# Softmax weights and the last merged chunk transposed by DMA instead of on TensorE, and the weights' product moved to a later slot

**Trace summary.** The page is one execution under the profiler, slowest core; times in us unless marked ns, Lnnn a source line. Parts: engine busy times, 40 slices in busy tenths (PEclk is TensorE's granted clock), DMA queues, the critical chain, the costliest instruction groups (busy, mean ns, idle before and its releaser), DMA issues.

```text
span 770.4 us, 10402 instructions
## 1 busy us (share of the span) xinstructions
PE 758.4 (98%) x3483; PEld 625.7 (81%) x3483; DVE 564.8 (73%) x1265; ACT 464.9 (60%) x697; POOL 122.1 (16%) x179
## 2 busy tenths in 40 slices
PE   8999999999999999999999999999999999999995
PEld 6888888888888888888888888888888888887884
DVE  5769847975895689479758956894798476966563
ACT  5686647656765675476657657764856663535441
POOL 6112011110101021101111120201021002512120
PEclk9999999999999999999999999999999999999998
DMA  9968767886788786778866786778676586798643
GB/s 254 241 170 219 205 163 214 193 217 179 184 209 198 192 208 181 199 192 197 212 174 203 200 217 170 203 188 215 174 213 182 181 222 182 217 331 268 190 153 109
DMA packets 225572, 154.44 MB, mean 200 GB/s; under 512 B 55408, under 2 KB 190576, under 8 KB 225392
## 3 DMA queue, kind: packets, MB, share of 16 engines
q1 hardware_dynamic: 225376, 153.53, 74.0%
q10 hardware_dynamic: 144, 0.26, 0.1%
HBM read 140.64 MB, written 2.11 MB: 185 GB/s over the span
## 4 chain that ended last, share of the span: by engine, by line
PE 95%; DMA 2%; issue 1%; DVE 1%; SPq 1%; ACT 0%; POOLq 0%; POOL 0%; DVEq 0%; ACTq 0%
PE pj L633 29%; PE pj L631 29%; PE pj L632 29%; DMA w_raw<-in_w_out_dram 1%; PE dn_ps L676 1%; PE pj L871 1%; PE pj L870 1%; PE pj L869 1%; DMA w_raw<-in_w_in_dram 1%; PE dn_ps L690 0%; PE dn_ps L685 0%; PE mo_ps L717 0%; PE dn_ps L677 0%; DVE w_lo L1169 0%; PE mo_ps L721 0%
## 5 line engine op out<-in xcount | busy, mean ns | idle before, releaser
L1169 DVE TENSOR_TENSOR w_lo<-w_raw,w_hi 128x1024 fp32r<-128x1024 f32 x251 | 312.6, 1250 | 138.1 <-ACT w_hi L885 137.1
L631 PE MATMUL pj<-w_hi,xt_hi 128*128 128x512 f32 x860 | 345.9, 402 | 1.2 <-DVE w_lo L1169 1.2
L633 PE MATMUL pj<-w_hi,xt_lo 128*128 128x512 f32 x860 | 336.6, 391 | 0.0
L632 PE MATMUL pj<-w_lo,xt_hi 128*128 128x512 f32 x860 | 335.8, 390 | 0.0
L885 ACT ACTIVATE w_hi<-w_raw 128x1024 fp32r<-128x1024 f32 x251 | 263.2, 1055 | 114.4 <-PE pj L633 88.3
L633 PEld LDWEIGHTS pj<-w_hi,xt_lo 128*128 128x128 f32 x860 | 161.4, 188 | 34.3
L631 PEld LDWEIGHTS pj<-w_hi,xt_hi 128*128 128x128 f32 x860 | 161.7, 188 | 33.5 <-issue 0.9
L632 PEld LDWEIGHTS pj<-w_lo,xt_hi 128*128 128x128 f32 x860 | 161.8, 188 | 31.4
L1356 DVE SCALAR_TENSOR_TENSOR xs<-lrep,xs 128x31 f32<-128x31 f32 (+30 forms) x496 | 88.9, 252 | 0.0
L550 POOL TENSOR_TENSOR xo<-v,own 128x128 f32<-128x128 f32 x16 | 13.6, 847 | 139.4 <-DVE v L1365 99.1
L1296 DVE SCALAR_TENSOR_TENSOR conv<-kk,hs,conv 128x255 f32<-128x255 f32 (+2 forms) x72 | 29.7, 480 | 0.0
(11 more groups left out here) (292 smaller groups left out, 760.6 us busy)
## 6 DMA issues: line engine op xcount, KB each, us to landing
w_raw<-in_w_in_dram SPq DMA_DIRECT2D x384, 256.0 KB, 3.3
w_raw<-in_w_out_dram SPq DMA_DIRECT2D x64, 256.0 KB, 4.0
w_raw<-in_w_branch_a_dram SPq DMA_DIRECT2D x32, 256.0 KB, 3.8
w_raw<-in_w_branch_b_dram SPq DMA_DIRECT2D x32, 256.0 KB, 3.7
gate<-in_x_dram SPq DMA_DIRECT2D x8, 256.0 KB, 5.2
gate<-in_x_dram SPq DMA_DIRECT2D x4, 512.0 KB, 7.7
gate<-in_final_norm_gain_dram SPq DMA_DIRECT2D x1, 1024.0 KB, 10.3
out_dram<-gate SPq DMA_DIRECT2D x4, 256.0 KB, 3.5
```

The costliest lines, as they stand in the source:

```text
L631: pe.matmul(bank[:, t, :], hi[:, k, tok], w_hi[:, slot, cs], start=(k == 0), stop=False)
L632: pe.matmul(bank[:, t, :], hi[:, k, tok], w_lo[:, slot, cs], start=False, stop=False)
L633: mm = pe.matmul(bank[:, t, :], lo[:, k, tok], w_hi[:, slot, cs], start=False, stop=(k == kt_all - 1))
L1169: dve.tensor_tensor(w_lo[:, slot, :], w_raw[:, slot, :], w_hi[:, slot, :].bitcast(F32), ALU.subtract).then_inc(lo_ready, 1)
```

**Old kernel.**

| what | value |
|---|---|
| median of the runs | 771.9 us |
| the profiled execution, its own time | 772.16 us |
| its span in the profile | 770.4 us |
| granted TensorE clock, mean | 0.997 |
| TensorE (PE) busy | 758.4 us, 98% of the span |
| VectorE (DVE) busy | 564.8 us, 73% |
| ScalarE (ACT) busy | 464.9 us, 60% |
| GpSimd (POOL) busy | 122.1 us, 16% |
| PE's share of the chain that ended last | 95% |
| DMA's share of that chain | 2% |
| DMA busy share and rate, 668 to 690 us | 0.93, 297 GB/s |

**Computes.**

```python
h = rms_norm(x, norm_gain)                       # x: 256 x 2048, f32
aq, ak, av, az, bqkv, bz, bbeta, balpha, gate_a, gate_b = split(h @ w_in)
# branch A, 8 heads of 128; with 256 tokens there is one block, so this is plain causal attention
lo = einsum('qd,kd->qk', q * 128 ** -0.5, k) - slope * dist        # masked to k <= q
p  = softmax(lo)                                 # the softmax weights, 256 x 256 per head
ya = (p @ v) * silu(az)
# branch B, 8 heads of 128: short conv + SiLU, gated delta rule, RMSNorm, * silu(bz)  -> yb
merged = sigmoid(gate_a) * (ya @ w_branch_a) + sigmoid(gate_b) * (yb @ w_branch_b)   # 256 x 2048
out = rms_norm(x + merged @ w_out, final_norm_gain)
```

**Modification.** For the first seven heads the softmax weights take the way of halves, DMA transpose and join, with the DMA issued behind the loads of unit 3 of the next head, the join in slot 47 and the product with v in slot 51, where the delta branch has a product too. The steps after it move to slots 53 and 60, and the DMA of that output from unit 6 to unit 9. The eighth head stays as it was. The fourth merged chunk goes by DMA like the other three, issued behind the loads of the output projection's eighth unit and ahead of x and the final gain.

```diff
-M_TURNED = [FIRST_B + BU * (c + 1) + 7 for c in range(NC - 1)]
+M_TURNED = [FIRST_B + BU * (c + 1) + 7 for c in range(NC)]
...
-J_YA, J_DN, J_YB, J_MO, J_BACK = 6, 14, 16, 22, 23
+J_P, J_YA, J_YA_LAST, J_DN, J_YB, J_MO, J_BACK = 3, 9, 6, 14, 16, 22, 23
...
-M_NAT, M_HALVES, M_JOIN, M_QK, M_EXP, M_PT, M_PV, M_YA, M_YT = 31, 33, 39, 40, 42, 44, 46, 48, 53
+M_NAT, M_HALVES, M_JOIN, M_QK, M_EXP = 31, 33, 39, 40, 42
+def late_slots(h):
+    return (44, 46, 48, 53) if h == H - 1 else (47, 51, 53, 60)
+def pya_count(h):
+    return min(2 * h + 2, 2 * H - 1)
...
+        p_halves = halves[:, :, :].rearrange("p e n -> p (e n)")[:, 0:6 * P]
...
+                if h and j == J_P:
+                    sp.wait_ge(pya_halves, pya_count(h - 1) - 1)
+                    sp.dma_start_transpose(turned[:, 0:6, :], p_halves).then_inc(pya_landed, 16)
                 if h and j == J_YA:
-                    sp.wait_ge(ya_halves, h)
-                    turn_y(ya_landed)
+                    sp.wait_ge(pya_halves, pya_count(h - 1))
+                    turn_y(pya_landed)
...
-                    sp.wait_ge(mT_done, 2)
+                    sp.wait_ge(m_apart, T * NC)
                     sp.dma_start(gate[:, NC:NC + NC // 2, :, :].rearrange("p c t n -> p (c t n)"),
...
-            for c in range(NC - 1):
+            for c in range(NC):
                 for t in range(T):
                     pool.wait_ge(merged, T * c + t + 1)
...
-                if s == M_PT:
+                if s == m_pt and h == H - 1:
                     pe.wait_ge(prob_ready, T * h + T)
...
+                            mo_step(s + SLOTS, h - 1)
...
-                    if c == 0 and j == 2:
-                        turn_merged_last()
...
+                    if h < H - 1:
+                        act.wait_ge(prob_ready, T * h + T)
+                        act.activation(p_halves.rearrange("p (e n) -> p e n", e=2), halves_of(prob[:, :]),
+                                       ACT.Copy).then_inc(pya_halves, 1)
+                m_pt, _, m_ya, m_yt = late_slots(h)
+                if s == m_pt and h < H - 1:
+                    act.wait_ge(pya_landed, 16 * (pya_count(h) - 1))
+                    joined(probT[:, :], turned[:, 0:6, :].rearrange("p (e b) n -> p e (b n)", e=2), pt_ready)
...
-                    if c < NC - 1:
-                        act.wait_ge(m_joined, 2 * c + half + 1)
-                    else:
-                        act.wait_ge(mT_done, half + 1)
+                    act.wait_ge(m_joined, 2 * c + half + 1)
```

More of the change, by code:

```diff
@@ L246, in build @@
         yb_hi_ready, yb_lo_ready = sem("yb_hi_ready"), sem("yb_lo_ready")
-        ya_halves, yb_halves, ya_landed, yb_landed = (sem(n) for n in ("ya_halves", "yb_halves", "ya_landed", "yb_landed"))
+        pya_halves, yb_halves, pya_landed, yb_landed = (sem(n) for n in (
+            "pya_halves", "yb_halves", "pya_landed", "yb_landed"))
         dn_halves_ready, mo_halves_ready, back_halves_ready = (sem(n) for n in (
@@ L260, in build @@
         m_apart, m_joined = sem("m_apart"), sem("m_joined")
-        mT_done, mT_hi_ready, mT_lo_ready = sem("mT_done"), sem("mT_hi_ready"), sem("mT_lo_ready")
+        mT_hi_ready, mT_lo_ready = sem("mT_hi_ready"), sem("mT_lo_ready")
         x_again = sem("x_again")
@@ L393, in _ @@
                 load(w_a, c * CH, j, FIRST_A + n)
-                if n == J_YA:
-                    sp.wait_ge(ya_halves, H)
-                    turn_y(ya_landed)
+                if n == J_YA_LAST:
+                    sp.wait_ge(pya_halves, pya_count(H - 1))
+                    turn_y(pya_landed)
             for c in range(0, NC):
@@ L717, in mo_step @@
                     pe.matmul(E[:, P:3 * P], moT[:, 0, P:2 * P], moT[:, 1, :], start=True, stop=True).then_inc(qk_done, 1)
-                if s == M_PT:
+                m_pt, m_pv, _, _ = late_slots(h)
+                if s == m_pt and h == H - 1:
                     pe.wait_ge(prob_ready, T * h + T)
@@ L722, in mo_step @@
                     mm.then_inc(pt_done, 1)
-                if s == M_PV:
+                if s == m_pv:
                     pe.wait_ge(pt_ready, h + 1)
@@ L819, in _ @@
                 unit(n % RING, FIRST_A + n, ya_hi, ya_lo, UK * j, pj[c % 2], H, free, between)
[L821 to L828, removed]
             for c in range(NC):
@@ L1007, in dn_step @@
                     act.wait_ge(yb_ready, T * h + T)
-                    act.wait_ge(ya_landed, 16 * h + 16)
+                    act.wait_ge(pya_landed, 16 * pya_count(h))
                     act.activation(halves[:, 0, :].rearrange("p (e n) -> p e n", e=2),
@@ L1050, in mo_step @@
                                    accum_out=mx[:, 3:4]).then_inc(prob_ready, 1)
-                if s == M_PT:
-                    act.wait_ge(pt_done, h + 1)
+                    if h < H - 1:
[6 more added lines that the diff above has]
+                    joined(probT[:, :], turned[:, 0:6, :].rearrange("p (e b) n -> p e (b n)", e=2), pt_ready)
+                if s == m_pt and h == H - 1:
+                    act.wait_ge(pt_done, 1)
                     act.activation(probT[:, :], C[:, 0:3 * P], ACT.Copy).then_inc(pt_ready, 1)
-                if s == M_YA:
+                if s == m_ya:
                     act.wait_ge(ya_ready, T * h + T)
@@ L1058, in mo_step @@
                     act.activation(halves[:, 0, :].rearrange("p (e n) -> p e n", e=2),
-                                   halves_of(ya[:, :, :].rearrange("p t n -> p (t n)")), ACT.Copy).then_inc(ya_halves, 1)
-                if s == M_YT:
-                    act.wait_ge(ya_landed, 16 * h + 16)
+                                   halves_of(ya[:, :, :].rearrange("p t n -> p (t n)")), ACT.Copy).then_inc(pya_halves, 1)
+                if s == m_yt:
+                    act.wait_ge(pya_landed, 16 * pya_count(h))
                     if not first:
@@ L1120, in merged_hi @@
                 for half in range(2):
-                    if c < NC - 1:
-                        act.wait_ge(m_joined, 2 * c + half + 1)
-                    else:
-                        act.wait_ge(mT_done, half + 1)
-                    m = (mT if c < NC - 1 else mo_ps)[:, half * CH:(half + 1) * CH]
+                    act.wait_ge(m_joined, 2 * c + half + 1)
+                    m = mT[:, half * CH:(half + 1) * CH]
                     act.activation(xt_hi[:, 4 * c + 2 * half:4 * c + 2 * half + 2, :].rearrange("p k t -> p (k t)"),
@@ L1418, in mo_step @@
                     dve.reciprocal(mx[:, 6:8], mx[:, 2:4]).then_inc(rsum_ready, 1)
-                if s == M_PV:
+                _, m_pv, _, m_yt = late_slots(h)
+                if s == m_pv:
                     dve.wait_ge(pv_done, h + 1)
@@ L1423, in mo_step @@
                     if not first:
-                        dve.wait_ge(ya_halves, h)
+                        dve.wait_ge(pya_halves, 2 * h)
                     for t in range(T):
@@ L1488, in merged_lo @@
             def merged_lo(c):
-                m = mT if c < NC - 1 else mo_ps
                 for half in range(2):
@@ L1492, in merged_lo @@
                     ks = slice(4 * c + 2 * half, 4 * c + 2 * half + 2)
-                    dve.tensor_tensor(xt_lo[:, ks, :].rearrange("p k t -> p (k t)"), m[:, half * CH:(half + 1) * CH],
+                    dve.tensor_tensor(xt_lo[:, ks, :].rearrange("p k t -> p (k t)"), mT[:, half * CH:(half + 1) * CH],
                                       xt_hi[:, ks, :].rearrange("p k t -> p (k t)").bitcast(F32),
```

**Forecast.** The prediction took TensorE to bound the kernel (busy 98% of the span): 771.9 - 2.9 (heads) + 1.0 (ScalarE's copies) + 3.9 (ninth unit's wait) = 773.9 us, range 769.6 to 776.6.

**Effect.** New time over old: 1.0147, so slower.

The changed kernel takes 783.48 us (median of four runs, 782.55 to 784.53) against 771.97 us: a ratio of 1.0147, 95% interval 1.0129 to 1.0165, so 11.5 us slower. The forecast of 773.9 us had the direction and a sixth of the size.

A forecast was written before the change was run, and what follows sets the result against it.

The forecast's parts named there:

- a gain of 1.9 us: Heads: 2.9 us off TensorE (transposes 2.4, product sharing a slot 0.5), against 1.0 us for longer ScalarE copies.
- TensorE bounds the kernel, so what leaves it in the heads comes off the time: Seven heads: three transposes leaving TensorE save 0.34 us per head, 2.4 us in all, unless a wait appears instead.
- The product that shares a slot may give 0.5 us: Heads: the weights' product, now in one slot with the delta branch's, may save an estimated 0.5 us.
- ScalarE's longer copies cost 1.0 us over all heads, at the eviction of the next head's bank: Heads: two longer copies each; the join precedes the bank's eviction with almost no slack, 1.0 us allowed over all heads.
- The ninth unit waits 3.9 us more, the transposes' 0.9 already taken off: Output projection: load behind x and final gain, delayed by the fourth chunk's transpose; 3.9 us, swallowing 0.9 us saved.
- The clock: TensorE's granted clock: the prediction has no term for it.

**Why the forecast had the direction and not the size.**

The main cause has two parts. In each head the change spared TensorE 1.0 us in a stretch where VectorE was only 0.43 us from setting the pace, made VectorE's chain 0.43 us longer there, so that the stretch became no shorter, and put 0.7 us of TensorE's work back behind it, where TensorE has no slack. At the end it delayed one load of weights, on which TensorE stood still long enough to run at half its clock afterwards. The kernel with only the change in the heads took 776.48 us against 771.9, so 4.6 us of the 11.5 are the heads', and 7.0 the output projection's.

The direction owes something to luck: for the heads I forecast a gain of 1.9 us (2.9 less 1.0 for the copies) and they lost 4.6. The right sign came from the output projection alone.

- **"TensorE bounds the kernel, so what leaves it in the heads comes off the time": wrong, and the step that failed first.** TensorE is busy for 98% of the span, but that says nothing of how close the next engine is. Between a head's QK product (slot 40) and the delta branch's product in slot 49, VectorE's chain (score maxima, the sub-steps of the triangular solve, four weight splits, then the operand of slot 49) was done only 0.43 us before TensorE asked for it, so of the 1.0 us that the DMA way took off TensorE there at most some 0.4 could be had. With the chain 0.43 us longer nothing was left: the product in slot 49 came at 14.06 us in place of 14.01. In the first head, where VectorE was 1.34 us ahead before, 0.81 us of it did come off.
- **"The product that shares a slot may give 0.5 us": wrong in sign.** It left the stretch ahead of slot 49 for slot 51, where TensorE has no slack; from slot 49 to slot 53 a head went from 5.99 to 6.71 us. Seven times 0.72 us, less the first head's 0.81, is 4.2 of the heads' 4.4 us in the trace. With the product moved to slot 48, and the softmax weights still transposed by DMA, the kernel took 772.23 us, a ratio of 1.0003 (0.9993 to 1.0013) to before: moving the product back gives nearly the whole loss of the heads back.
- **"ScalarE's longer copies cost 1.0 us over all heads, at the eviction of the next head's bank": the place was wrong and the size too small.** The eviction did come late, by two waits per head (0.25 and 0.27 us idle in the fourth head), but putting the join behind the eviction changed nothing (776.63 us): TensorE then waited 0.41 us for VectorE. What the copies cost goes through VectorE: the 0.84 us copy into halves stood ahead of a weight split, and VectorE paused 0.32 us for it. With the split first the kernel took 773.5 us, 3.1 less than with the join alone moved, and slot 49 was reached 0.3 to 0.4 us earlier than before the change. This and the product's move were each measured alone; together they come to more than the 4.6 us lost, and no run has both.
- **"The ninth unit waits 3.9 us more, the transposes' 0.9 already taken off": right.** The fourth chunk's DMA transpose stood ahead of x and the final gain on SyncE's queue, the ninth unit's load behind them, and the pause between two matmuls grew from 0.84 to 5.53 us, 4.7 more. With 0.3 us at the seventh unit, the first that needs the fourth chunk, and 0.9 less for the eight transposes that left TensorE, that makes 4.1. With the ninth unit's load issued ahead of x the kernel took 775.94 us, 7.5 less than the 783.48 of the whole change. The Trainium skill, page "DMA: Bandwidth & Descriptors", section "Queues, rings and completion order", says that the queue of an issuing engine is one ring on each of the same DMA engines and that descriptors are consumed in ring order; the trace agrees: this load landed 9.98 us after its issue, where the median of its kind is 3.9.
- **The clock: a term that the forecast put at nothing.** Behind the idle 5.14 us the granted clock was 0.52 from 706 to 712 us, and matmuls started 0.43 us apart in place of 0.23. With 42 idle transposes of the identity put into the pause the load was as late, the clock stayed at 1.00 and the kernel took 780.94 us: 2.5 us of the loss are the clock's. The Trainium skill, page "TensorE: Matmul & The Clock Gate", section "What's actually happening", gives TensorE two clocks, 1.2 GHz idle and 2.4 busy; half speed behind the pause is the lower of them. In the sum: 4.1 of waiting and 2.5 to 2.8 of clock make 6.6 to 6.9 us, where the output projection lost 6.8.

What stays open: how much of the product's 0.7 us could be had back by placing it elsewhere behind slot 49, and whether the product in slot 48 together with the weights' split first, and with the ninth unit's load ahead of x, would be faster than the kernel before. None of these was tried.

**What to carry to other kernels.**

An engine that is busy for 98% of a span may have another one right behind it: before work is counted as saved, look for the next instruction of that engine which needs another's result, and read how long before it the operand was ready (here 0.43 us). No more than that can be saved in the stretch, and less if the change makes the other engine's chain longer. Moving work past such a point costs its whole length if the engine sets the pace behind it. And a load's place in its queue is part of its time: what is issued ahead of it, and how long TensorE then idles, decide whether the clock is lost as well.

**What was not expected of the hardware.**

A pause of 5.14 us on TensorE, once, cost 2.5 us more than itself: the clock was granted at 0.52 from 706 to 712 us behind it, and not when the pause was filled with work whose result nobody reads (1.00 in the same stretch, idle there at most 0.70 us). Waits of about half a microsecond left the clock at 1.00: 0.46 us ahead of the ninth unit in the kernel before, 0.57 us with that unit's load ahead of x.
